# Forty-two of fifty-six filler matmuls on a zero tile leave a hybrid decoder trunk

**Profiler page.** One profiled execution on the slowest core, in us unless ns is written; L12 is line 12 of the kernel. 1 busy time (PEld: TensorE's weight loads), 2 busy tenths in 40 slices (PEclk: granted clock), 3 DMA queues, 4 the chain that ended last, 5 costly groups with the idle time before them and its releaser, 6 DMA issues.

```text
span 1282.0 us, 16453 instructions
## 1 busy us (share of the span) xinstructions
PE 1249.8 (97%) x6737; PEld 901.1 (70%) x6737; DVE 756.6 (59%) x733; ACT 606.0 (47%) x657; POOL 85.4 (7%) x94
## 2 busy tenths in 40 slices
PE   8999999999999799999999999999999999999997
PEld 6987999998988655666666666656566666566653
DVE  6996444555994654555555555555455556555454
ACT  5465344335463544545553444444454555354443
POOL 2510000000430200000000000000000000000000
PEclk9999999999999799999999999999999999999999
DMA  9623555553500899999999999999999999999993
GB/s 365 219 88 117 186 190 196 174 189 116 182 2 1 337 422 428 427 428 426 427 430 414 422 429 420 426 424 428 405 420 420 429 428 427 407 427 427 427 428 130
DMA packets 36454, 419.46 MB, mean 327 GB/s; under 512 B 5818, under 2 KB 6048, under 8 KB 7200
## 3 DMA queue, kind: packets, MB, share of 16 engines
q1 hardware_dynamic: 36176, 418.41, 79.5%
q10 hardware_dynamic: 208, 0.08, 0.0%
HBM read 417.43 MB, written 1.05 MB: 326 GB/s over the span
## 4 chain that ended last, share of the span: by engine, by line
PE 82%; DVE 7%; DMA 7%; ACT 2%; issue 1%; POOL 0%; SPq 0%; POOLq 0%; ACTq 0%; DVEq 0%
PE bank L1727 20%; PE bank L1747 13%; PE bank L1442 12%; PE bank L1733 10%; PE bank L1752 6%; DMA raw<-in_experts 5%; PE bank L1654 5%; PE bank L1428 4%; PE bank L1523 4%; DVE w_lo L1265 3%; PE bank L1710 2%; ACT w_hi L774 1%; DMA raw_more<-in_experts 1%; PE bank L1762 1%; PE bank L1800 1%
## 5 line engine op out<-in xcount | busy, mean ns | idle before, releaser
L1265 DVE TENSOR_TENSOR w_lo<-raw,w_hi 128x2048 fp32r<-128x2048 f32 x106 | 240.8, 2290 | 117.2 <-ACT w_hi L774 116.7
L774 ACT ACTIVATE w_hi<-raw 128x2048 fp32r<-128x2048 f32 x106 | 200.8, 1913 | 102.4 <-DMA raw<-in_experts 60.5
L1727 PE MATMUL bank<-w_hi,t_hi 128*128 128x512 f32 x448 | 180.8, 404 | 7.2 <-DVE w_lo L1265 7.2
L331 DVE TENSOR_TENSOR w_lo<-raw,w_hi 128x2048 fp32r<-128x2048 f32 x59 | 137.8, 2340 | 76.5 <-ACT w_hi L327 76.5
L1265 DVE TENSOR_TENSOR w_lo<-raw_more,w_hi 128x2048 fp32r<-128x2048 f32 x62 | 141.0, 2290 | 68.9 <-ACT w_hi L774 68.5
L1727 PE MATMUL bank<-w_hi,t_lo 128*128 128x512 f32 x448 | 177.6, 396 | 0.0
L1727 PE MATMUL bank<-w_lo,t_hi 128*128 128x512 f32 x448 | 177.4, 396 | 0.0
L774 ACT ACTIVATE w_hi<-raw_more 128x2048 fp32r<-128x2048 f32 x62 | 117.4, 1912 | 56.4 <-DMA raw_more<-in_experts 33.7
L327 ACT ACTIVATE w_hi<-raw 128x2048 fp32r<-128x2048 f32 x59 | 112.8, 1915 | 40.0 <-PE bank L1654 19.5
L1442 PE MATMUL bank<-t_hi,w_hi 128*128 128x256 f32 x416 | 118.7, 285 | 4.4 <-DVE t_lo L954 4.4
L1747 PE MATMUL bank<-raw,t_half 128*64 128x512 f32 x528 | 120.6, 595 | 0.0
(11 more groups left out here) (278 smaller groups left out, 1933.0 us busy)
## 6 DMA issues: line engine op xcount, KB each, us to landing
raw<-in_experts SPq DMA_DIRECT2D x101, 2048.0 KB, 14.1
raw_more<-in_experts SPq DMA_DIRECT2D x66, 2048.0 KB, 14.1
raw<-in_w_in SPq DMA_DIRECT2D x18, 1024.0 KB, 7.0
raw<-in_ffn_w_gate SPq DMA_DIRECT2D x11, 1024.0 KB, 4.9
raw<-in_ffn_w_up SPq DMA_DIRECT2D x11, 1024.0 KB, 4.9
raw<-in_ffn_w_down SPq DMA_DIRECT2D x11, 1024.0 KB, 4.9
raw<-in_w_out SPq DMA_DIRECT2D x8, 1024.0 KB, 5.0
raw<-in_experts SPq DMA_DIRECT2D x2, 1024.0 KB, 6.1
```

Of the source, the lines that this page charges most:

```text
L331: dve.tensor_tensor(w_lo[:, c % SPLIT, :], raw[:, c % RAW, :], w_hi[:, c % SPLIT, :].bitcast(F32), ALU.subtract).then_inc(lo_done, 1)
L774: act.activation(w_hi[:, c % SPLIT, :], raw_slot(m), ACT.Copy).then_inc(hi_done, 1)
L1265: dve.tensor_tensor(w_lo[:, c % SPLIT, :], raw_slot(AT[FULL, s, block]), w_hi[:, c % SPLIT, :].bitcast(F32), ALU.subtract).then_inc(lo_don ...
L1727: ins = pe.matmul(bank[i][:, :], t, w[b][:, k, i, :], start=(block == 0 and k == 0 and (a, b) == (0, 0)), stop=(block == 3 and k == 1 and ...
```

**Starting point.**

- time, median of 3: 1284.33 us (1282.05 to 1285.72)
- span of the profiled execution: 1282.0 us
- PE busy: 1249.8 us (97%), 6737 matmuls
- DVE busy: 756.6 us (59%)
- ACT busy: 606.0 us (47%)
- chain that ended last, by engine: PE 82%, DVE 7%, DMA 7%, ACT 2%, issue 1%
- HBM read: 417.43 MB
- matmuls of `warm`: 56, 379 ns each by the median, starts from 1.3 to 422.0 us

**Computes.**

```python
def swiglu(h, w_gate, w_up, w_down):
    return (jax.nn.silu(h @ w_gate) * (h @ w_up)) @ w_down

def mixer(h, w_in, ...):
    z = h @ w_in
    rq, rk, rv, rg, sq, sk, sv, cu = jnp.split(z, SPLITS, axis=-1)
    y_ret = retention(rq, rk, rv, rg, ret_gn_g)
    y_swa = sliding_window_attention(sq, sk, sv, sinks)
    y_conv = conformer_conv(cu, dw_w, dw_b, ln_g, ln_b, pw_w)
    return jnp.concatenate([y_ret, y_swa, y_conv], axis=-1) @ w_out

def reference(x, ...):
    for l in range(DEPTH):                       # DEPTH = 2
        x = x + mixer(rmsnorm(x, norm_mix_g[l]), ...)
        h = rmsnorm(x, norm_ffn_g[l])
        if l % 2 == 0:
            x = x + swiglu(h, ffn_w_gate[0], ffn_w_up[0], ffn_w_down[0])
        else:
            x = x + moe(h, moe_router[0], moe_w_gate[0], moe_w_up[0], moe_w_down[0])
    return rmsnorm(x, final_norm_g)
```

**Modification.** Eight calls of `warm` are deleted: the ones ahead of the two turns of probabilities in each mixer (4 and 5 matmuls, in two mixers), ahead of the first mixer (6), after the first output projection (4), after the dense SwiGLU (4), after the routing's logits (4) and ahead of the gather of the experts' tokens (6). That is 42 matmuls. One wait goes too, on the seventh part of z, which the next wait in the list covers. The first fourteen stay.

```diff
--- before.py
+++ after.py
@@ -1547,11 +1547,8 @@
                         turn_attention()
                     elif q == 6:
                         score()
-                pe.wait_ge(*at(l, "z_copied", 6))
-                warm(1, 4)
                 turn_probs(0)
                 turn_retention()
-                warm(1, 5)
                 pe.wait_ge(*at(l, "z_copied", 7))
                 turn_probs(1)
 
@@ -1620,7 +1617,6 @@
                 project(2, (2, 3))
                 if l == 0:
                     project(3)
-                    warm(3, 4)
                 else:
                     project(3, (0, 1, 2))
                     turn_x(0, 0)
@@ -1632,7 +1628,6 @@
             pe.wait_ge(gain_loaded, 16 * 4)
             pe.transpose(bank[2][:, 0:4 * KD], gain_rows[:, :], ident[0:4 * KD, 0:4 * KD]).then_inc(gain_turned, 1)
             turn_rows(0)
-            warm(3, 6)
             mixer(0)
             turn_rows(1)
 
@@ -1699,7 +1692,6 @@
             pe.matmul(bank[2][:, 16:24], ones, sel[:, 8:16], start=False, stop=True).then_inc(counted, 1)
             pe.matmul(bank[3][:, 0:16], before, sel, start=True, stop=True)
             pe.matmul(bank[3][:, 8:16], ones, sel[:, 0:8], start=False, stop=True, skip_group_check=True).then_inc(ranked, 1)
-            warm(0, 6)
 
             def gather(n, q, b):
```

**Estimate beforehand.** TensorE waits for other engines at the fillers and the experts run at the DMA's pace, so only clock falls (4.2 us) and a later gather (0.3 us) add: 1284.3 + 4.5 = 1288.8, taken as 1288.5 us, range 1283.5 to 1295.

**After the run.** About level: a run takes 0.14% more time than it did.

The changed kernel took 1286.39 us (median of 19 runs, 1283.93 to 1288.81), the kernel before 1284.98 us beside it (19 runs, 1282.05 to 1286.42). The ratio is 1.0014 with a 95% interval of 1.0008 to 1.0020: slower by 1.0 to 2.6 us, 1.8 us in the middle; the two medians are 1.41 us apart.

What follows compares the result with a forecast made beforehand.

Steps and rivals of the forecast that it cites:

- Nothing is gained by taking the fillers out: At the fillers' gaps TensorE waits for VectorE, so removing 42 fillers takes nothing off the path; direct gain zero.
- Five places could fall, about 2.0 falls in the mean: Start, two mixers' softmax, norms before channel mixer and second mixer: 0.6 + 2 x 0.4 + 2 x 0.3 = 2.0 falls, 4.2 us.
- 2.1 us for a fall: Each clock fall before dense matmuls: about 4.2 us at half speed, losing 2.1 us; read after TensorE's idle 430-434 us.
- The late gather is swallowed by the experts' stage, 0.3 us: Gather may be 2 us later, but experts run at the DMA's 427 GB/s and the ring covers it; 0.3 us added.
- The strongest way to the other side: Transposes in the gaps hold the clock except at the start, whose loss slack swallows; time stays at 1284.5 us.

**Why the prediction came out right in its direction and too high in its size.**

**The cause, outright.** The 42 matmuls on zeros cost nothing where they stood, since TensorE waited for other engines there, and they made falls of its clock rarer: ahead of the routing it fell in 2 of 28 gaps that had their fillers and in 9 of 23 that had not. Without them the granted clock was at 0.50 while dense matmul work that sets the end ran: in the profiled execution from 13.8 to 17.2 us (48 matmuls took 7.45 us, not 6.12) and from 116.2 to 123.0 us (7.88 us, not 6.12, and 0.25 us in the transposes ahead of them). The dense work had begun 0.76 us earlier in that execution, so the shift was +2.6 us at the end of the dense layer, and it was there at the routing and at the end of the span (1284.6 against 1282.0 us). Nor does it rest on one profile: the mean granted clock was 0.988 in 19 executions of the changed kernel and 0.992 in 35 of the kernel before. With three of four pairs of experts left out of both kernels, so that little scatter is left, the fillers' removal made 657.66 us into 659.95 us, no run of one among those of the other, and the same two units of work took 7.45 and 7.79 us instead of 6.12. The full kernel showed a ratio of 1.0014 (1.0008 to 1.0020), 1284.98 to 1286.39 us.

**The forecast as a whole.** 4.2 us over the kernel before were forecast and 1.8 us (1.0 to 2.6) measured. The larger chance, 0.54, was given to a kernel more than 0.3% slower, and the time fell into the 0.42 for within 0.3%.

**Nothing is gained by taking the fillers out.** Right. Where fillers had stood TensorE was idle for 3.05, 1.64 and 1.57 us in the changed kernel where it had been 2.64, 0.57 and 0.69 us, and the engines that it waited for kept their pace. The gap at the start was to grow to about 4 us; it grew to 3.05 us, as the first weights landed 0.76 us sooner in that execution.

**Five places could fall, about 2.0 falls in the mean.** The number agrees with the profiles: two in the changed kernel, two in the same kernel with one pair of experts. How it was shared out was in part luck. In the profiles without a gap's own fillers the start fell in four of five and the first norm in two of three, which was more than was counted for them, the second norm in none of three and the softmax gaps in three of twelve, which was less. What was not foreseen is that the start also falls with its six fillers there (two of six profiles), so removing them changes a chance and not a certainty. The Trainium skill, "TensorE: Matmul & The Clock Gate", Part 1 (What's actually happening), says that the monitor behind the clock runs free of the kernel's start, so that where the clock switches varies from run to run. The traces agree: with the same six fillers ahead of it the start fell in two profiles and not in the four others.

**2.1 us for a fall.** This is the term that was mis-sized. It was read from one gap behind the gather: half clock over 4.2 us of dense work, and half of it lost. There it is right, as the chain of the kernel before shows for the experts' matmuls of 512 columns, behind that gap and at full clock:

```profile
435.19 13.31 PE bank L1727 x48
524.59 8.37 PE bank L1727 x36
```

At the pace of the second row 48 matmuls take 11.2 us, so that fall cost 2.1 us. Ahead of the routing it is less. Measured, a fall at the start cost 1.33 us (3.4 us at half clock), one at the first norm 1.76 us in the dense unit and 0.25 us in the turn ahead of it (6.8 us at half clock), one in a softmax gap 1.4 to 1.6 us, and falls forced with 6 us more of idle time ahead of the two norms 0.7 and 0.9 us, though the clock was at half for 10.2 us each time. Two things make it smaller. Only the part of the half-clock time under work on the path counts. And a matmul of 256 columns does not double: in the changed kernel they follow each other every 0.21 us at half clock, against 0.13 us at full clock, so four microseconds at half clock lose 1.5 us and not 2. The other part of the error is that the kernel before has falls itself. By the shares above the changed kernel has 1.6 falls more than the kernel before (0.47 at the start, 0.67 at the first norm, 0.5 in the softmax gaps), and at their measured prices that makes 2.7 us, an estimate from few profiles; with one pair of experts 2.3 us were measured.

The Trainium skill, "TensorE: Matmul & The Clock Gate", Terms, gives the penalty as about the throttled time times one minus the ratio of the clocks, that is half of it. By the mean clocks of the two kernels with one pair of experts (0.983 and 0.975 of about 658 us) the one without fillers spent some 10.5 us more at half clock, and half of that, an estimate by this page, is 5.3 us; 2.3 us were measured. Here the rule comes out too high, since part of that time is waits; the measurement decides.

**The late gather is swallowed by the experts' stage, 0.3 us.** Half right. In the changed kernel the first expert matmul started 3.5 us late (438.70 against 435.19) and the end was 2.6 us late, so the 0.9 us of the slower gather were given back. But with 24 more fillers ahead of the gather, which put the first expert matmul off by 4.8 us in effect, the ratio was 1.0016 (1.0006 to 1.0026), some 2.1 us. The experts' stage takes up a part of a delay, not all. With one pair of experts, the 28 fillers of the softmax gaps, the routing and the gather together were worth 0.81 us, with overlapping ranges (656.27 to 658.71 and 657.21 to 660.16 us); whether that is more than chance, and how it splits between softmax and routing, stays open.

**The strongest way to the other side** was that transposes in the gaps hold the clock and the loss at the start is swallowed. The first half held in many gaps and executions (no fall in 9 of 12 softmax gaps), but not at the first norm (two falls in three profiles). The second did not hold: with one pair of experts and the same start of the dense work (13.34 and 13.36 us) the unit at the start took 1.33 us more without fillers, and at the last part of the first mixer's output projection that kernel was 1.40 us late (104.68 against 103.28 us).

**Why the whole kernel shows it so faintly.** Groups of fillers taken out one by one gave ratios of 1.0007 (0.9997 to 1.0016) for the start, 1.0012 (1.0002 to 1.0023) for the two norms, 1.0010 (1.0000 to 1.0020) for the rest: they add up to more than the whole and none can be told from its neighbours. From the routing to the end the full kernels took between 863.5 and 866.2 us in the profiled executions (matmuls of the routing's counts to the end of the span; 418.21 to 1282.0 us before, 420.50 to 1286.7 us with the 28 out). It is not the fillers alone: the changed kernel, with the same program behind the routing as the one with the 28 out, took 863.8 us. That scatter is larger than a fall. Its cause was not looked into.

**What to carry to other kernels.**

Filler matmuls in a gap where TensorE waits anyway were free here. What they are worth is what the dense work on the path loses at half clock right behind the gap, times how much rarer they make a fall: count the matmuls that still run slow after the gap, not the time at half clock, and take the loss of a matmul from rows with the same number of columns. The places worth them first were the ones where falls were seen most and dense work follows, the start and the first norm; transposes in a gap did not rule a fall out (first norm two of three, softmax three of twelve). For a difference of 0.2% in a long kernel whose last stage scatters, cut that stage out of both versions and compare those.

**What was not expected of the hardware.**

- Idle gaps of 7.9 us (clock at half for 10.2 us) cost less, 0.7 to 0.9 us, than the short gap of the first norm, in which the clock fell late (6.8 us at half), 2.0 us: what counts is how far into the dense work full speed comes back, 1.3 to 1.7 us against 4.4 us.
- Six fillers did not always hold the clock through the 1.7 to 2.6 us of idle time that follow: two of six profiles show 0.50 within the first projection all the same.
- The same loss of clock costs matmuls of 512 columns more: 0.43 us apart at half clock and 0.23 us at full clock, against 0.21 and 0.13 us for 256 columns.
- The experts' stage, paced at 427 GB/s, took 845.9 us from its first matmul to the end in the changed kernel and 848.6 us in the one with 28 fillers out, which runs the same program there.
